# A two-layer recurrent decoder trunk on one core: norms by feature block, products sorted by tile size, router counts ahead of the conditioning groups

**Profiler page.** The page is one execution under the profiler, slowest core; times in us unless marked ns, Lnnn a source line. Parts: engine busy times, 40 slices in busy tenths (PEclk is TensorE's granted clock), DMA queues, the critical chain, the costliest instruction groups (busy, mean ns, idle before and its releaser), DMA issues.

```text
span 1548.2 us, 19861 instructions
## 1 busy us (share of the span) xinstructions
PE 1361.2 (88%) x8168; PEld 804.4 (52%) x8168; DVE 564.9 (36%) x1281; ACT 252.6 (16%) x468; POOL 31.0 (2%) x28
## 2 busy tenths in 40 slices
PE   5788999998689999995899998889889679999994
PEld 2465677755445544443566665444456444444442
DVE  0534663333432322324444102667610333223233
ACT  2233223020211101001232112112100211000001
POOL 0000000000000000000000002110000000000000
PEclk8899999779799999998899999777689789999997
DMA  9403123468069999975122723133450089999950
GB/s 390 166 1 126 56 89 140 161 254 358 0 273 419 419 418 403 391 287 233 55 109 109 279 110 109 70 109 114 170 225 0 0 345 419 419 417 406 388 215 35
DMA packets 53086, 336.22 MB, mean 217 GB/s; under 512 B 5136, under 2 KB 5648, under 8 KB 15488
## 3 DMA queue, kind: packets, MB, share of 16 engines
q1 hardware_dynamic: 51664, 323.52, 52.2%
q0 software_dynamic: 1328, 11.36, 1.9%
HBM read 318.90 MB, written 15.96 MB: 216 GB/s over the span
## 4 chain that ended last, share of the span: by engine, by line
PE 80%; DVE 9%; DMA 4%; ACT 2%; issue 2%; SPq 1%; POOL 1%; DVEq 0%; ACTq 0%; POOLq 0%
PE bank L678 27%; PE bank L1229 21%; PE bank L1199 5%; PE bank L1262 4%; DMA pool<-moe_w_up_in 3%; PE bank L695 3%; PE bank L727 2%; PE bank L749 2%; PE bank L1131 2%; DMA pool<-w_ada_in 1%; PE bank L709 1%; PE bank L1073 1%; DVE h L1767 1%; PE bank L811 1%; DVE pool L2165 1%
## 5 line engine op out<-in xcount | busy, mean ns | idle before, releaser
L678 PE MATMUL bank<-h,pool 128*128 128x320 f32 x1280 | 365.1, 445 | 10.7 <-DVEq L1734 3.3
L1229 PE MATMUL bank<-pool 128*32 128x512 f32 (+1 forms) x2304 | 341.0, 594 | 14.5 <-PE bank L1229 6.2
L678 PEld LDWEIGHTS bank<-h,pool 128*128 128x128 f32 x1280 | 246.4, 195 | 119.2 <-issue 18.8
L1229 PEld LDWEIGHTS bank<-pool 128*32 128x32 f32 (+1 forms) x2304 | 106.5, 118 | 229.0 <-issue 215.5
L1199 PE MATMUL bank<-pool 128*128 128x128 f32 (+1 forms) x768 | 94.7, 282 | 9.6 <-issue 9.6
L1199 PEld LDWEIGHTS bank<-pool 128*128 128x128 f32 (+1 forms) x768 | 91.2, 196 | 11.7 <-issue 9.7
L1262 PE MATMUL bank<-pool 128*128 128x320 f32 x256 | 76.1, 442 | 9.3 <-PE bank L1229 6.8
L678 PE MATMUL bank<-pool 128*128 128x320 f32 x256 | 72.0, 445 | 5.4 <-DVEq L1734 5.0
L1262 PEld LDWEIGHTS bank<-pool 128*128 128x128 f32 x256 | 46.2, 190 | 50.7 <-issue 31.0
L695 PE MATMUL bank<-pool,cs 128*32 128x512 f32 x384 | 56.3, 705 | 17.5 <-DMA small<-small_in 11.1
L2292 DVE SCALAR_TENSOR_TENSOR x<-bank,pool,x 128x256 f32<-128x256 f32 x64 | 30.7, 480 | 107.8 <-PE bank L1262 107.5
(11 more groups left out here) (398 smaller groups left out, 1283.5 us busy)
## 6 DMA issues: line engine op xcount, KB each, us to landing
pool<-moe_w_gate_in SPq DMA_DIRECT2D x64, 1024.0 KB, 12.9
pool<-moe_w_up_in SPq DMA_DIRECT2D x64, 1024.0 KB, 15.6
pool<-moe_w_down_in SPq DMA_DIRECT2D x64, 1024.0 KB, 10.7
pool<-w_ada_in SPq DMA_DIRECT2D x48, 1024.0 KB, 7.9
pool<-ssd_w_in_in SPq DMA_DIRECT2D x20, 1024.0 KB, 6.7
pool<-ab_w_in_in SPq DMA_DIRECT2D x16, 1024.0 KB, 23.8
pool<-ssd_state_in SPq DMA_DIRECT2D x4, 2048.0 KB, 10.6
ssd_s_out<-pool SPq DMA_DIRECT2D x4, 2048.0 KB, 7.2
```

Source lines behind the costliest of these rows:

```text
L678: mm = pe.matmul(b[:, 0:T], ws[kk // 4][:, kk % 4, mt * P:(mt + 1) * P], rhs[:, kk * T:(kk + 1) * T], start=(kk == 0), stop=(kk == nk - 1))
L1229: mm = pe.matmul(b[at:at + w_, :], lhs(kk0 + kk)[:, at:at + w_], ws[e][:, o_:o_ + BANK], start=(first and kk == 0), stop=(last and kk == p ...
```

**Starting point.**

| what | value |
|---|---|
| runs | 1543.08 us median of 3 (1537.25 to 1558.65) |
| profiled execution, its own time | 1550.09 us |
| its span, first to last instruction | 1548.2 us |
| mean granted TensorE clock | 0.914 of full speed |
| PE busy | 1361.2 us, 88% of the span |
| DVE, ACT busy | 564.9 us, 252.6 us |
| chain that ended last | PE 80%, DVE 9%, DMA 4%, ACT 2%, issue 2% |
| DMA | 336.22 MB, mean 217 GB/s, 419 GB/s in the fullest slices |

**Reference program.**

```python
mod = silu(c) @ w_ada[layer] + b_ada[layer]          # 6 x 1024 per sequence
sh_m, sc_m, g_m, sh_f, sc_f, g_f = split(mod, 6)
h = rmsnorm(x, norm_mix) * (1 + sc_m) + sh_m
x = x + g_m * mixer(h)      # layer 0: gated delta rule + HGRN2 heads, chunks of 64; layer 1: SSD
h = rmsnorm(x, norm_ffn) * (1 + sc_f) + sh_f
x = x + g_f * moe(h)        # 16 experts, group-limited top 2, router shared
# after both layers
y = rmsnorm(x, norm_final)
# rmsnorm: x * rsqrt(mean(x*x over 1024 features) + eps) * gain
# scan of a chunk, both kinds of heads:  o = (q*decay) @ state + att @ v
# SSD:  y = (cb*seg*dt) @ x + (C @ state) * exp(cum)
```

**Patch.** It does five things. (1) Each norm is taken by feature block: ACT squares a block into `SQUARES` as soon as DVE has finished that block of x, PE's sum waits block by block, DVE does the sample columns first and then the prompt blocks, every second of which ACT scales and shifts, and the next small product waits block by block (`h_ready`). The last norm is one DVE instruction per block, and y leaves in four stores. (2) x is loaded first, and the first norm's sum stands ahead of the first conditioning groups. (3) `chunk_outputs` and SSD's `back` issue their products sorted by tile size over several banks; in `back` two products of 128 columns become one of 256. (4) The router's counts stand ahead of all conditioning groups of the experts' start. (5) The overflow branch stands ahead of the last combine. Buffers are moved so that `SQUARES` can share `HTOK`. The instructions of the overflow pass, which are branched around here, are as before.

```diff
+            sp.dma_start(x[:, :], a["x_t"]).then_inc(x_in, 16)
             sp.dma_start(cs[:, :], a["c_t"]).then_inc(cond_in, 16)
-            load_cond(COND_FIRST[0][:1])
             for dst, src in ((const, a["consts"]), (small, a["small"])):
                 sp.dma_start(dst[:, :], src).then_inc(consts_in, 16)
-            load_cond(COND_FIRST[0][1:])
-            sp.dma_start(x[:, :], a["x_t"]).then_inc(x_in, 16)
+            load_cond(COND_FIRST[0])
...
-            store(out["y"].rearrange("(k p) n -> p k n", p=P), h[:, :].rearrange("p (k n) -> p k n", k=DK))
+            y_out = out["y"].rearrange("(k p) n -> p k n", p=P)
+            for k0 in range(0, DK, 2):
+                store(y_out[:, k0:k0 + 2, :], h[:, k0 * T:(k0 + 2) * T].rearrange("p (k n) -> p k n", k=2))
...
             def norm_sum():
 
-                from_act()
                 b = bank_for_act()
                 for kk in range(DK):
-                    mm = pe.matmul(b[:, 0:T], ones, h[:, kk * T:(kk + 1) * T], start=(kk == 0), stop=(kk == DK - 1))
+                    pe.wait_ge(squares_ready, n.up(squares_ready))
+                    mm = pe.matmul(b[:, 0:T], ones, SQUARES[:, kk * T:(kk + 1) * T], start=(kk == 0), stop=(kk == DK - 1))
                 mm.then_inc(act_full, 1)
+
+            def h_ready(kk):
+
+                if kk % 2 == 0:
+                    pe.wait_ge(h_scaled, n.up(h_scaled))
+                else:
+                    pe.wait_ge(h_shifted, n.up(h_shifted))
...
-            def chunk_outputs(c, state, q, v, att):
+            def chunk_outputs(c, mixers):
 
                 tile, o = divmod(c, 2)
-                b = bank_for_act()
-                for hh in range(HEADS):
-                    i = tile * HEADS + hh
-                    if state is not None:
-                        pe.matmul(b[:, hh * C:(hh + 1) * C], state[:, hh * P:(hh + 1) * P], tok(q, i, o), start=True, stop=False)
-                    mm = pe.matmul(b[:, hh * C:(hh + 1) * C], col(v, i, P, half(o)), col(att, i, C, half(o)), start=(state is None), stop=True)
-                mm.then_inc(act_full, 1)
+                banks = [bank_for_act() for _ in mixers]
+                for b, (state, q, v, att) in zip(banks, mixers):
+                    for hh in range(HEADS if c else 0):
+                        pe.matmul(b[:, hh * C:(hh + 1) * C], state[:, hh * P:(hh + 1) * P], tok(q, tile * HEADS + hh, o), start=(hh == 0), stop=False)
+                for b, (state, q, v, att) in zip(banks, mixers):
+                    for hh in range(HEADS):
+                        i = tile * HEADS + hh
+                        mm = pe.matmul(b[:, hh * C:(hh + 1) * C], col(v, i, P, half(o)), col(att, i, C, half(o)), start=(c == 0 and hh == 0), stop=(hh == HEADS - 1))
+                    mm.then_inc(act_full, 1)
...
-                    for j in range(4):
-                        b = bank_for_dve()
+                    banks = [bank_for_dve() for _ in range(4)]
...
-                conditioning(COND_ROUTE[layer])
                 from_dve()
                 b = bank_for_dve()
...
-                conditioning(COND_RANK[layer])
+                conditioning(COND_ROUTE[layer] + COND_RANK[layer])
...
-                combine(PASSES - 1, 0)
-                combine(PASSES - 1, 1)
                 pe.wait_ge(overflow_known, layer + 1)
                 with pe.If(pe.value_load(overflow[0:1, layer:layer + 1], min_val=0, max_val=1) > 0):
                     overflow_pass(layer)
+                combine(PASSES - 1, 0)
+                combine(PASSES - 1, 1)
...
+            def squares_of_x(after):
+
+                for kk in range(DK):
+                    if after:
+                        act.wait_ge(x_ready, n.up(x_ready))
+                    act.activation(SQUARES[:, kk * T:(kk + 1) * T], x[:, kk * T:(kk + 1) * T], ACT.Square).then_inc(squares_ready, 1)
...
+                def shifted(kk):
+                    hp = h[:, kk * T:kk * T + PROMPT]
+                    dve.wait_ge(dve_step, n.up(dve_step))
+                    ts(hp, hp, modv[:, first + DK + kk, 0:1], modv[:, first + kk, 0:1], ALU.mult, ALU.add).then_inc(h_shifted, 1)
...
+            def final_norm():
+
+                for kk in range(DK):
+                    cols = slice(kk * T, (kk + 1) * T)
+                    ins = stt(h[:, cols], x[:, cols], W("norm_final")[:, kk:kk + 1], rs[:, :], ALU.mult, ALU.mult)
+                    if kk % 2:
+                        ins.then_inc(out_ready, 1)
```

More of the change, by code:

```diff
@@ L1370, in squares, with scaled @@
                 act.activation(dst, src, ACT.Square).then_inc(pe_from_act, 1)
+            def squares_of_x(after):
[3 more added lines that the diff above has]
+                    act.activation(SQUARES[:, kk * T:(kk + 1) * T], x[:, kk * T:(kk + 1) * T], ACT.Square).then_inc(squares_ready, 1)
+            def scaled(layer, first):
+                mv = (mod0[:, :], MOD1)[layer].rearrange("p (f m) -> p f m", m=MODS)
+                for kk in range(0, DK, 2):
+                    act.wait_ge(normed, n.up(normed))
+                    hp = h[:, kk * T:kk * T + PROMPT]
+                    act.activation(hp, hp, ACT.Identity, scale=mv[:, first + DK + kk, 0:1], bias=mv[:, first + kk, 0:1]).then_inc(h_scaled, 1)
             def conditioning(groups):
@@ L1697, in _ @@
             for layer in range(2):
+                root(1.0 / D)
                 conditioning(COND_FIRST[layer])
-                act.wait_ge(x_in, 16)
-                squares(h[:, :], x[:, :])
-                root(1.0 / D)
+                scaled(layer, 0)
                 if layer == 0:
@@ L1705, in _ @@
                     ssd()
-                squares(h[:, :], x[:, :])
+                squares_of_x(True)
                 root(1.0 / D)
+                scaled(layer, 24)
                 experts(layer)
-            squares(h[:, :], x[:, :])
+                squares_of_x(True)
             root(1.0 / D)
@@ L2296, in outputs @@
                     xs = v3(x[:, :], DK)[:, 4 * half_:4 * half_ + 4, PROMPT:T]
-                    step(tt(xs, xs, v3(TMP[:, 4 * half_ * C:(4 * half_ + 4) * C], 4), ALU.add))
+                    return tt(xs, xs, v3(TMP[:, 4 * half_ * C:(4 * half_ + 4) * C], 4), ALU.add)
                 for p_ in range(PASSES):
@@ L2303, in experts @@
                     if p_:
-                        outputs(0)
+                        step(outputs(0))
                     b = bank()
@@ L2310, in experts @@
                     if p_:
-                        outputs(1)
+                        step(outputs(1))
                     b = bank()
@@ L2320, in experts @@
                     done(tt(PT, PT, rs[:, :], ALU.add), pt_ready)
[L2321 to L2322 removed]
                 with dve.If(dve.value_load(overflow[0:1, layer:layer + 1], min_val=0, max_val=1) > 0):
                     overflow_pass(layer)
+                for half_ in range(2):
+                    outputs(half_).then_inc(x_ready, 4)
+                    n.up(x_ready, 4)
             def overflow_pass(layer):
```

88 lines of the change are left out of this document (52 added, 36 removed).

**Predicted.** PE holds 80% of the chain of waits, partly at its lower clock (mean 0.914). Terms sum to 62.7 us: 1550.1 to 1487.4 on the profile's scale, 1480 on the median's; range 1468 to 1493, wider 1456 to 1508.

**Outcome.** Faster: a run takes 3.8% less time than it did.

The changed kernel takes 1483.89 us (median of 4 runs, 1481.56 to 1491.79) against 1540.68 (4 runs): 0.9618 of the time before, 95% interval 0.9533 to 0.9702. (The 1543.08 of the table before is the median of three of these four.) The forecast was 1480.

What follows compares the result with a forecast made beforehand.

Steps and rivals of the forecast that it cites:

- (3): End of layer 0's experts and norm of mixer 1: gain 11.9 us, 10 to 12.5, after 1.0 for the moved branch.
- (4): Last norm and store of y: earlier squares, shorter multiplication and split stores gain 9.7 us, 6.5 to 11.
- Start: Kernel start to first projection: x loaded ahead, norm's sum done meanwhile; gain 7.4 us, 5 to 10.5.
- Two router norms: Norms ahead of the two routers: sum follows projections at once, shorter tail; 7.4 us each, 14.8 together, 12 to 16.
- Layer 1's router: Layer 1's router: two conditioning groups fit into the ranking's time, 6.28 us leave the path; gain 6.7, 5 to 7.3.
- (5): Layer 0's router: counts come earlier; gather 0.9 us earlier plus a covered 1.33 wait on up weights; gain 2.2, 0 to 4.
- d: Price of the overflow branch moved ahead of the combine: between 0.4 and 1.6 us, taken as 1.0.
- (8): SSD's output banks: waiting for four banks outweighs sorting at the lower clock; -2 us for four groups, -5 to +8.5.
- the rival "slower": Clock falls behind sparse PE work, projections after blockwise norms start at the lower level; up to 1578 us; chance 0.03.
- (7): Chunk outputs of three chunks, sorted at 0.236 us a product: gain 12 us, 4 to 17.
- (7)'s upper end: Chunk outputs: conditioning products behind return to 1.92 us, another 5.2 us over three chunks, making 17.
- 4.6 for the full clock: SSD's output banks at full clock: one group's products take 4.6 us, end at 1000.9, a gain of 2.1.

Runs made afterwards that it cites:

- after_again: The changed kernel, unchanged, measured again in the same rounds as the version with announced branch and SSD banks in pairs; 1487.05 us, 0.9583 of before.
- e1: Changed kernel with the overflow branch of PE and DVE behind the last combine again; 1489.05 us, 0.9664 of before.
- e2: Changed kernel with PE's overflow pass cut to one wait, flag read and branch kept; 1468.61 us, 0.9531 of before.
- e8: Changed kernel with PE's small product behind a norm waiting for all eight blocks of h; 1494.67 us, 0.9703 of before.
- b2: Changed kernel with SSD's output banks two and two and PE's overflow pass behind two branches in a row; 1475.64 us, 0.9555 of before.
- e6: Changed kernel with SSD's output banks in the old order and with the old waits; 1489.09 us, 0.9665 of before.
- e3: Changed kernel with PE's branch and overflow pass left out, other engines keeping theirs; 1475.65 us, 0.9564 of before.

**Why the prediction was right, step by step.**

The time came within 4 us (1483.9 for 1480), in part by luck. On the scale of the profiles 62.7 us were forecast and 68.5 came: (3) and (4) gave 10.2 less than forecast, while the stretch of the chunks and that of SSD gave 4.0 and 9.6 more. By the medians, where 63 were forecast, it is 56.8.

**Steps that held.** Start, 8.4 for 7.4 (its own terms add up to 7.5). Two router norms, 14.0 for 14.8, with the 0.30 us ahead of the sum and 9.9 behind it. Layer 1's router, 6.7 for 6.7. In layer 0 the gather came 1.0 us earlier for 0.9: ACT's copy of the third group waits for DVE's queue, which reaches the add only behind the route, as said:

```profile
405.40 0.14 DVE L2321 CAST overflow<-pool 1x1 int32<-1x1 f32 x1
...
406.04 0.60 ACT L1411 ACTIVATE cond<-bank 128x512 f32<-128x512 f32 x1 [5.99 <-DVEq L1768]
...
408.55 5.80 PE L1216 MATMUL bank<-pool 128*128 128x128 f32 x48
```

The passes behind gained 3.3 instead of the 1.3 that the earlier trace rows show as one wait.

One thing in (5) was not foreseen. With no conditioning group ahead of the counts PE stands 2.49 us there, for DVE. In this execution the counts behind it ran at the full clock (1.00 in 393.57 to 397.10 us); in after_again they and the conditioning product behind them ran at the lower (0.51 in 401.98 to 408.50). In eight of the twelve other traces, all but e1, e2, e8 and b2, layer 0's gather comes 24.0 us behind the router's product: not 1.0 earlier than before (22.6), but 1.4 later.

**The step that failed: d, the price of the moved branch,** in (3) and (4). It was taken as 0.4 to 1.6 us, from the 1.19 us of "issue" in the earlier trace rows and ACT's 1.64. Those rows do not hold the stall, which the residual and the squares had covered. The trace of before has the fetch, under a wait that its timeline puts down to ACT's square:

```profile
719.44 4.63 PE L727 MATMUL bank<-h,const 128*128 128x320 f32 x8 [5.66 <-ACT h L1370]
```

In these 5.66 us a packet of instructions starts on the same queue (q8), at 716.7 us. The 1.19 us of "issue" that (3) took for the branch come later, behind a second such packet at 722.9. Uncovered the stall is 7.9 us in layer 0 and 4.6 in layer 1 (e2), so (3) gave 4.6 for 11.9 and (4) 6.8 for 9.7. All else in these terms held: without the stall the inversion comes 11.1 us behind the last down product, and my sum had 7.4 for combine and residual (707.98 to 715.41) and 3.4 for the rest. The size of the stall was in no row.

**The term that was mis-sized the other way: the clock.** (8) and the rival "slower" price a product at the lower clock at twice its time at the full one. In the trace of before eight products of 128x512 take 1.92 us at a granted clock of 1.00 (1230.38 us) and 3.64 at 0.50 (283.04): 1.9 times. (7) foresaw 12 for the outputs, which gave 10.6 in this execution and 7.2 in after_again. The stretch gave 5.4 more, but not where (7)'s upper end had its 5.2: the conditioning products right behind the three chunks gained 1.2, and a run of products shortly behind the third chunk 3.3 (granted clock 0.62 in 321.4 to 330.3 us before, 1.00 in 300.3 to 305.9 after). (8) was right that four banks cost what sorting gives (134.0 against 134.4 us), so that -2 was near the 0.4 measured, and near with its 7.8 us behind DVE's last update (7.1 to 8.3 came); its 4.6 for the full clock is not what its prices give when halved, 3.9, and only the upper end rests on it. But layer 1 gained 7.2 more that no step had: 3.6 ahead of SSD, where the first projections run at the full clock (17.50 for 20.27), and 3.7 behind it. One group of products, half of it between SSD's groups and half behind the last, by line (busy us, mean ns of one record): before, after, and in e6, where SSD's output banks have the old order.

```profile
L1073 PE MATMUL bank<-pool,const 128*128 128x320 f32 x32 | 16.4, 686 | 2.0 <-ACT pool L1370 2.0
```

```profile
L1090 PE MATMUL bank<-pool,const 128*128 128x320 f32 x32 | 9.7, 446 | 2.0 <-ACT pool L1387 2.0
```

```profile
L1090 PE MATMUL bank<-pool,const 128*128 128x320 f32 x32 | 13.4, 577 | 2.0 <-ACT pool L1387 2.0
```

The rival "slower" feared a clock that falls behind sparser work. The opposite came: the blockwise norm keeps PE standing for a shorter time (6.09 us, with a granted clock of 1.00 behind it), and e8, where it stands longer again (9.21, and 0.50), gives back 1.8 of the 2.8 us that the first projections gained. For the products between and behind SSD's groups e6 shows that the sorted output banks bring about half of the gain (13.4 us with the old order, 9.7 sorted, 16.4 before); what brings the other half is not shown.

**What to carry to other kernels.**

The visible rest of a hidden wait was not its price here (1.19 us of "issue" before, 7.9 and 4.6 uncovered): before moving something out from under its cover, look for it in the trace (here the packets of instructions), or take it away in a run and measure. Where products are sorted over several banks, count what the bank wait costs, and sort over as many banks as are free early; two were worth 8.4 us here, four nothing. Here a stall taken out uncovered the next late transfer (10.31 us of waiting for SSD's constants in e2), so look where each load lands against the new time and not the old.

**What the runs showed of the hardware.**

Ahead of the combine, behind a branch over 144 products, PE stood 7.3 to 8.0 us while weights were being loaded (end of layer 0) and 4.4 to 4.9 where none were (layer 1), in eight traces, b2's two branches among them; without a branch 1.23, and with the branch announced ahead of the last down products at most 0.5 more than that. That the loads make the difference between the layers is not shown.

The same instructions ran at different clocks from execution to execution. Windows of 250 to 300 us (PE's granted clock is the third number from the right), of e2 and then of e3, which do not differ up to there:

```profile
250.00:300.00 50.00, 48.35 (x545) 38.59 (x548) 22.69 (x68) 11.18 (x18) 1.64 (x3) 0.93 0.57 216
```

```profile
250.00:300.00 50.00, 48.68 (x445) 37.59 (x448) 20.24 (x59) 8.93 (x14) 1.10 (x2) 0.80 0.47 176
```

From the first projection to the end of layer 0's last one, e2 took 327.5 us, e3 337.2, the changed kernel 330.5 and, again, 337.2. What decides it stays open; it is 9.7 of the 13.7 us between the profiled executions of e2 and e3.
